# Prompt attention inside the key-value expansion, and sample attention with its two key halves on two column halves

**Trace summary.** The page is one execution under the profiler, slowest core; times in us unless marked ns, Lnnn a source line. Parts: engine busy times, 40 slices in busy tenths (PEclk is TensorE's granted clock), DMA queues, the critical chain, the costliest instruction groups (busy, mean ns, idle before and its releaser), DMA issues.

```text
span 3618.2 us, 54195 instructions
## 1 busy us (share of the span) xinstructions
PE 3264.6 (90%) x22046; PEld 3005.8 (83%) x22046; DVE 1618.7 (45%) x1742; ACT 1148.5 (32%) x1129; POOL 134.7 (4%) x147
## 2 busy tenths in 40 slices
PE   5999659979999999999887877888999999999987
PEld 4998537669999999999887854334999999999987
DVE  4655345645444444444555322111554444444444
ACT  2333411113333333343342223221333333423333
POOL 2000000002000000000010000000100000000002
PEclk9999856679999999999998866998999999999998
DMA  4545200115455555555443211214555555555542
GB/s 127 162 129 154 92 12 25 49 48 166 151 164 166 168 164 162 163 165 168 130 137 105 68 53 30 76 52 114 154 153 163 163 164 166 168 163 162 164 138 85
DMA packets 454679, 456.20 MB, mean 126 GB/s; under 512 B 22217, under 2 KB 440074, under 8 KB 453981
## 3 DMA queue, kind: packets, MB, share of 16 engines
q1 hardware_dynamic: 454608, 455.23, 41.1%
HBM read 446.97 MB, written 8.22 MB: 126 GB/s over the span
## 4 chain that ended last, share of the span: by engine, by line
PE 84%; DVE 7%; ACT 4%; issue 3%; DMA 1%; SPq 0%; POOL 0%; ACTq 0%; DVEq 0%; POOLq 0%
PE ps L1154 81%; PE ps L1161 2%; ACT Wh L1184 2%; DVE Wl L1508 1%; DVE acc L1605 1%; DVE Al L1531 0%; DVE TT L1781 0%; DMA W<-in_w_in_a 0%; DVE kpT L2007 0%; SPq L466 0%; ACT sc L1427 0%; DMA gw<-in_lru_wi 0%; DVE hT L1535 0%; POOL ssacc L2061 0%; ACT ckT L1454 0%
## 5 line engine op out<-in xcount | busy, mean ns | idle before, releaser
L1508 DVE TENSOR_TENSOR Wl<-W,Wh 128x2048 fp32r<-128x2048 f32 (+2 forms) x408 | 910.3, 2233 | 1114.9 <-ACT Wh L1184 1099.1
L1184 ACT ACTIVATE Wh<-W 128x2048 fp32r<-128x2048 f32 (+2 forms) x408 | 758.1, 1860 | 1227.8 <-PE ps L1154 1208.5
L1154 PE MATMUL ps<-Ah,Wh 128*128 128x288 f32 x3344 | 991.4, 296 | 33.3 <-DVE Wl L1508 27.9
L1154 PE MATMUL ps<-Al,Wh 128*128 128x288 f32 x3344 | 990.0, 296 | 0.0
L1154 PE MATMUL ps<-Ah,Wl 128*128 128x288 f32 x3344 | 990.0, 296 | 0.0
L1154 PE MATMUL ps<-Bh,Wh 128*128 128x288 f32 x2704 | 799.2, 296 | 11.5 <-DVE Bl L1822 10.3
L1154 PE MATMUL ps<-Bh,Wl 128*128 128x288 f32 x2704 | 799.9, 296 | 0.0
L1154 PE MATMUL ps<-Bl,Wh 128*128 128x288 f32 x2704 | 799.9, 296 | 0.0
L1154 PEld LDWEIGHTS ps<-Ah,Wh 128*128 128x128 f32 x3344 | 629.9, 188 | 38.2 <-DVE Wl L1508 27.8
L1154 PEld LDWEIGHTS ps<-Al,Wh 128*128 128x128 f32 x3344 | 630.5, 189 | 0.5
L1154 PEld LDWEIGHTS ps<-Ah,Wl 128*128 128x128 f32 x3344 | 629.8, 188 | 0.3
(11 more groups left out here) (392 smaller groups left out, 2679.7 us busy)
## 6 DMA issues: line engine op xcount, KB each, us to landing
W<-in_w_up SPq DMA_DIRECT2D x128, 1024.0 KB, 5.6
W<-in_w_down SPq DMA_DIRECT2D x128, 1024.0 KB, 5.3
W<-in_w_in_a SPq DMA_DIRECT2D x48, 1024.0 KB, 5.4
W<-in_w_ple_gate SPq DMA_DIRECT2D x32, 1024.0 KB, 5.3
W<-in_w_out_a SPq DMA_DIRECT2D x16, 1024.0 KB, 5.4
CK<-in_cache_ckv SPq DMA_DIRECT2D x64, 256.0 KB, 2.5
W<-in_w_o_c SPq DMA_DIRECT2D x16, 1024.0 KB, 5.4
W<-in_w_ukv SPq DMA_DIRECT2D x12, 1024.0 KB, 5.6
```

Source lines behind the costliest of these rows:

```text
L1154: return m.nc.tensor.matmul(out, w, x, start=start, stop=stop)
L1184: last = A(x, w, ACT.Copy)
L1508: last = TT(low, w, f(high), SUB)
```

**Starting point.**

| | before |
|---|---|
| time, median of three runs | 3619.72 us (3614.05 to 3621.49) |
| span of the profiled execution | 3618.2 us |
| TensorE busy in the span | 3264.6 us (90%) |
| VectorE, ScalarE, GpSimd busy | 1618.7, 1148.5, 134.7 us |
| share of TensorE in the chain that ended last | 84% |
| stretch of expansion | 2010 to 2106 us |
| stretch of prompt attention | 2106 to 2244 us |
| stretch of sample attention | 2244 to 2507 us |

**Computes.**

```python
# prompt: 16 heads, 256 tokens, ckv [256, 512], kpe [256, 64]
k_nope = einsum('bsc,chn->bshn', ckv, w_uk)
v      = einsum('bsc,chv->bshv', ckv, w_uv)
s = (einsum('bqhn,bkhn->bhqk', qn, k_nope) + einsum('bqhr,bkr->bhqk', qp, kpe)) * MLA_SCALE
o = einsum('bhqk,bkhv->bqhv', softmax(where(causal, s, -inf)), v)
# samples: 8 of 4 tokens, 16 heads (64 rows each), 1024 cached tokens by a page table, then the new tokens
q_lat = einsum('bthn,chn->bhtc', q_nope, w_uk) * MLA_SCALE
def online(carry, ck, kp, mask):
    m, l, acc = carry
    s = einsum('bhtc,bkc->bhtk', q_lat, ck) + einsum('bhtr,bkr->bhtk', q_rot, kp)
    m_new = maximum(m, max(s, -1)); pr = exp(s - m_new[..., None]); corr = exp(m - m_new)
    return m_new, l * corr + sum(pr, -1), acc * corr[..., None] + einsum('bhtk,bkc->bhtc', pr, ck)
o = einsum('bhtc,chv->bthv', acc / l[..., None], w_uv)
```

**Patch.** Expansion and prompt attention become one unrolled sequence: while pair i of heads is expanded, the scores, transposes and values of pair i-1 are put between its products, with keys and values in two buffers each and without the copies to fixed buffers (GpSimd has no part any more). The first sample's pages are transposed among the last pair's attention.

The samples become one unrolled sequence of eight. The 1024 keys of a sample are two halves of 512. Scores of one half go to partitions 0 to 63, of the other to 64 to 127 of one bank, by matmuls on columns 0 to 63 or 64 to 127 of TensorE, issued in turn; the rope part of both is one product with a block-diagonal query. Each half has its own maximum and sum; a small product swaps them between the halves, and a factor for each half is computed from them. The values are accumulated in two halves in the same way, scaled on the way out, and added when they are transposed, by a product with a stacked identity. VectorE and ScalarE share the copies of the transposed pages. The projection of the latent result goes to four groups of 32 columns in turn. Cached pages and the later weight blocks are loaded in another order.

```diff
@@ tensor_program: expansion and prompt attention
-    pe.wait_ge(m.kv_ev, 9)
-    with pe.Fori(0, 8) as t:
-        pe.wait_ge(m.pa_stage, 2 * t + 2)
...
+    def prompt_scores(i):
+        pe.wait_ge(m.kv_kc, i + 1)
+        for u in range(2):
+            qp, kp = m.qp[64 * u:64 * u + 64, i, :], m.kpe[64 * u:64 * u + 64, :]
+            for c0, at, n in ((0, 0, 128), (128, 128, 256)):
+                mm(ps[:, 5 + u, at:at + n], m.qn[:, 2 * i + u, c0:c0 + 128], m.kno[:, i % 2, u, 0:n], True, False)
+                last = mm(ps[:, 5 + u, at:at + n], qp[:, c0:c0 + 128], kp[:, 0:n], False, True)
+            last.then_inc(m.pa_s, 1)
...
+    for i in range(8):
...
+        last.then_inc(m.kv_t, 1)
+        if i:
+            prompt_scores(i - 1)
...
+        last.then_inc(m.kv_k, 1)
+        if i:
+            pe.wait_ge(m.kv_vc, i)
...
+        last.then_inc(m.slot_used, 1)
+        if i:
+            prompt_turned(i - 1)
+            pe.wait_ge(m.kv_ev, i)
...
+        last.then_inc(m.kv_q, 1)
+        if i:
+            prompt_values(i - 1)
@@ tensor_program: samples
-            for k in range(4):
-                mm(o, ql[k], ck[:, k, :], k == 0, False)
-            last = mm(o, qr, kp, False, True)
+    def scores(s):
...
+        mm(ps[:, 3, :], m.QB[:, s, :], m.kpT[:], True, False)
+        for k in range(4):
+            q = m.qlat[:, k, s].rearrange("p h t -> p (h t)")
+            for c in range(2):
+                last = mm(ps[64 * c:64 * c + 64, 3, :], q, m.ckT[:, k, 512 * c:512 * c + 512], False, k == 3)
+        last.then_inc(m.sa_s, 1)
+    def halves_swapped(s):
+        pe.wait_ge(m.sa_l, s + 1)
+        pe.wait_ge(m.sa_kc, min(s + 2, BS))
+        mm(ps[:, 2, 0:2], m.swap[:], m.st[:, s % 2, 0:2], True, True).then_inc(m.sa_sw, 1)
+    def values(s):
...
+        mm(ps[0:64, 6, :], m.PTn[0:NS, :], m.ckn[0:NS, :], True, False)
+        for j in range(4):
+            for c in range(2):
+                last = mm(ps[64 * c:64 * c + 64, 6, :], m.PT[:, 128 * j + 64 * c:128 * j + 64 * c + 64],
+                          m.CK[s % 4][:, 4 * c + j, :], j == 0 and c == 1, j == 3)
+        last.then_inc(m.spv_mm, 1)
+    def latent_turned(s):
...
+            last = mm(ps[:, 7, 64 * k:64 * k + 64], m.acc64[:, 128 * k:128 * k + 128], m.fold[:], True, True)
+    for s in range(1, BS):
+        page_columns(s)
+        rope_columns(s)
+        probs_turned(s - 1)
+        new_scores(s)
+        halves_swapped(s - 1)
+        if s >= 2:
+            latent_turned(s - 2)
+        scores(s)
+        values(s - 1)
@@ tensor_program: projection of the latent result
-            last = mm(ps[0:NS, h // 4, 128 * c:128 * c + 128], m.accT[:, i, h, :], m.W[:, j, 128 * h:128 * h + 128],
+            c, g = h // 4, h % 4
+            last = mm(ps[32 * g:32 * g + 32, 0, 128 * c:128 * c + 128], m.accT[:, i, h, :],
@@ vector_program: what joins the two halves of a sample
+        V.tensor_copy(w[:, 2:4], ps[:, 2, 0:2]).then_inc(m.sa_nt, 1)
+        dve.wait_ge(m.sa_nt, s + 1)
+        TT(w[:, 5:6], w[:, 0:1], w[:, 2:3], ALU.min).then_inc(m.sa_both, 1)
...
+        own.after(TT(w[:, 8:9], w[:, 1:2], w[:, 6:7], MUL))
+        own.after(STT(w[:, 9:10], w[:, 3:4], w[:, 7:8], w[:, 8:9], MUL, ADD))
+        own.after(V.reciprocal(w[:, 10:11], w[:, 9:10]))
+        TT(w[:, 11:12], w[:, 10:11], w[:, 6:7], MUL).then_inc(m.sa_f, 1)
```

More of the change, by code:

```diff
@@ L365, in memory @@
     m.c = at("c", o + 8 * T1, [8, NT])
[L366 to L375, removed]
+    m.qlat = at("qlat", o, [4, BS, HM, TS])
+    m.mx2 = at("mx2", o + 8192, [4, 4])
+    m.fold = at("fold", o + 8192 + 64, [64])
+    m.swap = at("swap", o + 8192 + 64 + 256, [128])
+    assert 8192 + 64 + 256 + 512 <= 8 * T1
+    m.QB = at("QB", o + 8 * T1, [BS, 128])
     o += 16 * T1
@@ L600, in sync_program @@
     wk = a["w_ukv"][0].rearrange("(k p) n -> p k n", p=128)
-    with sp.Fori(0, 2) as t:
-        for i in range(4):
-            load(S_UKV, i, t, wk[:, :, ds(t * 2048 + 512 * i, 512)], lambda x: x.rearrange("p (k n) -> p k n", k=4))
+    for i in range(4):
+        load(S_UKV, i, 0, wk[:, :, 512 * i:512 * i + 512], lambda x: x.rearrange("p (k n) -> p k n", k=4))
     sp.wait_ge(m.ctok_done, BASE["ctok_done"] + 6)
@@ L609, in sync_program @@
     small(a["kpe_s"][0].rearrange("b t n -> (b t) n"), m.ctok[0:NS, 2, 512:576], m.o_c)
+    for i in range(4, 8):
+        load(S_UKV, i, 0, wk[:, :, 512 * i:512 * i + 512], lambda x: x.rearrange("p (k n) -> p k n", k=4))
     wk4 = a["w_ukv"][0].rearrange("(k p) (h g n) -> p k h g n", p=128, h=HM, g=2)
     cache_pages(sp, m, a)
-    sp.wait_ge(m.spv_mm, 6)
     for i in range(4):
+        sp.wait_ge(m.spv_mm, 6 + i // 2)
         load(S_OV, i, 0, wk4[:, i, :, 1, :], lambda x: x.rearrange("p (h n) -> p h n", h=HM))
@@ L630, in cache_pages @@
     sp.wait_ge(m.l_pg, 16)
[L632 to L649, removed]
+    for s in range(BS):
+        r = s % 4
+        if s == 0:
+            sp.wait_ge(m.slot_used, S_KPE + 2)
+        elif s == 1:
+            sp.wait_ge(m.split_done, S_UKV + 6)
+        elif s == 2:
+            sp.wait_ge(m.split_done, S_UKV + 8)
+        elif s == 3:
+            sp.wait_ge(m.pa_o, 8)
+        else:
+            sp.wait_ge(m.spv_mm, s - 3)
+        for n in range(NPG):
+            page = sp.value_load(m.pgs[0:1, NPG * s + n:NPG * s + n + 1], min_val=0, max_val=ck.shape[0] - 1)
+            sp.dma_start(m.CK[r][:, n, :], ck[ds(page, 1), :, :].rearrange("g p n -> (g p) n")
+                         ).then_inc(m.cache_full[r], 16)
+            sp.dma_start(m.KP[r][:, n % 4, n // 4, :], kp[ds(page, 1), :, :].rearrange("g p n -> (g p) n")
+                         ).then_inc(m.cache_full[r], 16)
 def tensor_program(pe, m):
     mm, tr = pe_matmul(m), pe_transpose(m)
-    pe.sem_inc(m.pa_o, 1)
     ps = m.ps
@@ new lines, in prompt_turned, with prompt_values @@
+    def prompt_turned(i):
+        for u in range(2):
+            pe.wait_ge(m.pa_p, 2 * i + u + 1)
+            for g in range(3):
+                last = tr(ps[:, 5 + u, 128 * g:128 * g + 128], m.sc2[:, u, 128 * g:128 * g + 128], 128)
+            last.then_inc(m.pa_t, 1)
+    def prompt_values(i):
+        pe.wait_ge(m.kv_vc, i + 1)
+        if i:
+            pe.wait_ge(m.patt_out, i)
+        for u in range(2):
+            pe.wait_ge(m.pa_tc, 2 * i + u + 1)
+            v0, v1 = (m.vtok[:, i % 2, c, 128 * u:128 * u + 128] for c in range(2))
+            o = ps[:, 7, 256 * u:256 * u + 256]
+            mm(o[:, 0:128], v0, m.PT2[:, u, 0:128], True, True)
+            mm(o[:, 128:256], v0, m.PT2[:, u, 128:256], True, False)
+            last = mm(o[:, 128:256], v1, m.PT2[:, u, 256:384], False, True)
+        last.then_inc(m.pa_o, 1)
@@ new lines, in tensor_program @@
+    for i in range(8):
+        j = ring(S_UKV, i) % 2
+        wh = m.Wh[:, j, :].rearrange("p (k h g n) -> p k h g n", k=4, h=2, g=2)
+        wl = m.Wl[:, j, :].rearrange("p (k h g n) -> p k h g n", k=4, h=2, g=2)
+        pe.wait_ge(m.split_done, S_UKV + i + 1)
+        for h in range(2):
+            for k in range(4):
+                mm(ps[:, h, 128 * k:128 * k + 128], wh[:, k, h, 0, :], m.identr[:], True, False)
+                last = mm(ps[:, h, 128 * k:128 * k + 128], wl[:, k, h, 0, :], m.identr[:], False, True)
+        last.then_inc(m.kv_t, 1)
+        if i:
+            prompt_scores(i - 1)
+        for h in range(2):
+            for k in range(4):
+                last = products(ps[:, 2, 256 * h:256 * h + 256], wh[:, k, h, 0, :], wl[:, k, h, 0, :],
+                                m.ckh[:, k, 0:SEQ], m.ckl[:, k, 0:SEQ], k == 0, k == 3)
+        last.then_inc(m.kv_k, 1)
+        if i:
+            pe.wait_ge(m.kv_vc, i)
+        for c in range(2):
+            o = ps[:, 3, 256 * c:256 * c + 256]
+            for k in range(4):
+                xh, xl = m.ckh[:, k, 128 * c:128 * c + 128], m.ckl[:, k, 128 * c:128 * c + 128]
+                mm(o, xh, wh[:, k, :, 1, :], k == 0, False)
+                mm(o, xh, wl[:, k, :, 1, :], False, False)
+                last = mm(o, xl, wh[:, k, :, 1, :], False, k == 3)
+        last.then_inc(m.slot_used, 1)
+        if i:
+            prompt_turned(i - 1)
+            pe.wait_ge(m.kv_ev, i)
+        pe.wait_ge(m.kv_tc, i + 1)
+        for h in range(2):
+            for k in range(4):
+                last = mm(ps[:, 4, 128 * h + 32 * k:128 * h + 32 * k + 32], m.wukT[:, h, 128 * k:128 * k + 128],
+                          m.qn[:, 2 * i + h, SEQ:NT], True, True)
+        last.then_inc(m.kv_q, 1)
+        if i:
+            prompt_values(i - 1)
@@ new lines, in page_columns, with rope_columns @@
+    def page_columns(s):
+        pe.wait_ge(m.cache_full[s % 4], 256 * (s // 4) + 256)
+        for n in range(NPG):
+            if n >= 2:
+                pe.wait_ge(m.sa_odd if n % 2 else m.sa_even, 4 * s + n // 2)
+            for k in range(4):
+                last = tr(ps[:, n % 2, 128 * k:128 * k + 128], m.CK[s % 4][:, n, 128 * k:128 * k + 128], 128)
```

(227 more changed lines are left out.)

280 lines of the change are left out of this document (70 added, 210 removed).

**Predicted.** TensorE was taken to bound the stretch, unevenly. 234 + 263 = 497 us becomes about 300, and 6 more: 3,620 - 200 = 3,420, or 3,430 us with some weight on partial overlap; range 3,390 to 3,490.

**Outcome.** The edit saved 6.4% of the run time.

| | before | after |
|---|---|---|
| time, median | 3618.97 us (3614.05 to 3621.49) | 3386.33 us (3375.43 to 3391.63) |
| ratio | 1 | 0.9358, interval 0.9339 to 0.9376 |
| span of the profiled execution | 3618.2 us | 3373.6 us |
| TensorE busy in the span | 3264.6 us (90%) | 3098.2 us (92%) |
| first product of the expansion to first product of the output projection | 519.17 us | 287.63 us |

The kernel is 232.6 us faster. The stretch that the change touches is 231.5 us shorter, so all of the gain lies there.

A forecast was written before the change was run, and what follows sets the result against it.

The forecast's parts named there:

- both mechanisms: Expansion and attention: one pair's softmax hides behind the next pair's expansion; samples: scores and values overlap as pairs on two column halves.
- discount: Sample attention: some weight on column halves that overlap only in part, moving the total from 3,420 to 3,430 us.
- 145 us for expansion with attention inside: Expansion and prompt attention, eight pairs: 123 us near full clock, 184 at the present clock, 145 taken, against 234.
- Sample attention: 155 us forecast: Eight samples: about 19 us each with overlapping halves, 155 us with start and tail, against 263.
- the likelier case: Sample attention: column halves truly overlap, scores and values fall to about 4.5 us each, about 19 us a sample.
- The fallback: Sample attention: halves served one after the other, near 26 us a sample and 215 us in all.
- The projection: 6 us forecast: Output projection, as the prediction calls it: its 15.54 us drop by about 6.
- the weight transfers start early enough: Weight and cache transfers: said to start early enough; no size given.
- The way to slower: Sample attention: no overlap, shape changes drain TensorE before a longer chain, 35 us a sample, 3,640 us; slower given 0.02.
- about 11 us a pair of heads: Expansion with prompt attention: VectorE has about 11 us of work per pair and should not bind.
- 497: Expansion with prompt attention plus sample attention before the change, 234 + 263 us; forecast to become about 300.
- the forecast's rounding: Whole kernel: 497 us becoming about 300, and 6 more, was taken as 200 us off 3,620.

**Why the prediction was right in kind and short in size.**

The forecast was 3,430 us with a range of 3,390 to 3,490; 3386.33 was measured, just under the range. The direction and both mechanisms were right; two terms were sized too large and a discount was wrong.

The changed stretch runs from the first product of the key-value expansion to the first product of the output projection. A record is one entry of TensorE in the trace.

**Main cause.** The changed stretch fell from 519.2 to 287.6 us because TensorE, which bounds it, waits almost nowhere now, is granted full clock, and works on two key halves at once. In the six middle turns of expansion and attention it was busy for 93.33 of 93.33 us at a granted clock of 1.00, where it had 0.82 and 0.54; a pair of heads takes 15.45 us in place of 29.25. A sample's turn takes 17.53 us in place of about 31.

**The term that failed: 145 us for expansion with attention inside.** The prediction gave 123 us for dense work at full clock, 184 for the clock as before, and took 145 "since waits fall short of vanishing". They vanished. From the first product to the last scores it took 125.5 us, and what was left of the last pair, about 2 us, went in among the first sample's pages: about 127.5 us, 4.5 above the figure for full clock. The step that failed is the 22 us that were put on top of it for waits.

The rows split the 106 us that were saved here. Windows of expansion and prompt attention, before and after (start:end, length, TensorE busy, weight loads, VectorE, ScalarE, GpSimd; granted clock; share of DMA, GB/s), then what TensorE waited for in its prompt attention before (us in total, times, longest):

```profile
2010.10:2244.00 233.90, 185.33 (x912) 150.95 (x912) 64.71 (x150) 65.83 (x126) 4.93 (x8) 0.65 0.12 32
```

```profile
1997.32:2122.81 125.49, 125.49 (x895) 111.02 (x896) 63.72 (x155) 44.47 (x92) 0.00 (x0) 0.97 0.26 74
```

```profile
PE ps L1154 <- ACT qp L1422: 24.7, 8, 3.1
PE ps L1161 <- DVE sc L1976: 19.2, 16, 2.2
```

Before, TensorE was idle for 48.6 us, 24.7 of them for the copies to fixed buffers, which are gone, and 19.2 for the softmax, which is hidden. It is idle no more. The other 58 us are the 912 records, as many as before, which took 185.3 us and now take about 127.5 at the higher clock.

Two runs show how the two parts hang together. With the waits of the kernel before filled by idle products, order, copies and waits unchanged, the clock rose to 1.00 in the settled turns of its attention, and its stretch became 27.2 us shorter, though the idle products take time of TensorE themselves: the clock follows the waits, and it alone is worth that much. With the attention of the kernel after put back directly behind its own pair, the stretch grew by 40.2 us: 20.7 us of TensorE waiting for the softmax, and the rest products at a clock of 0.83. The clock is in both sizes, so they are not two parts of a sum. What the copies and the loop are worth by themselves wasn't run alone.

In the expansion of the kernel before, four idle products a turn left the clock at 0.85 and the time at 93.25 us; with eight a turn it was 0.95, and the 96 us became 85.3 with the idle products in them. Each is the reading of one execution.

**Sample attention: 155 us forecast, about 145 measured.** That the halves overlap was the likelier case, at 19 us a sample; it was 17.5. The fallback was also well placed: with the halves kept apart by a small product over the whole array a sample took 25.3 us, against the 26 of the forecast. That run loses 61.8 us of the stretch, some 57 of them the overlap itself. The other half of the 118 us saved in this stage (two ends of a loop, where a sample's values stood alone; four rope transposes in place of eight; copies shared by two engines) was not taken apart by runs. The windows of the stage, before and after, say this much:

```profile
2244.00:2506.90 262.90, 219.82 (x829) 98.66 (x830) 36.11 (x107) 60.14 (x113) 0.02 (x1) 0.90 0.26 70
```

```profile
2124.87:2269.77 144.90, 136.93 (x786) 71.62 (x787) 50.95 (x151) 41.61 (x96) 0.00 (x0) 1.00 0.40 111
```

TensorE's idle time fell from 43.1 to 8.0 us, so 35 us of the gain are waits. The prediction had taken this stage as nearly all TensorE. Some 26 us of busy time beyond the overlap went as well, with the clock that rose from 0.90 to 1.00 and with products that are gone; their shares stay open.

**The discount.** The sum came to 3,420, and 10 us were added for halves that overlap only in part. They overlap in full: sixteen records take 3.65 us when the halves are issued in turn, and the eight of one half, kept apart from the other, take 3.65 us alone. Issued one half after the other the sixteen took 5.42 us, and the stretch was 28.4 us longer. The Trainium skill, "TensorEngine Tiling (Array Packing)", section Key Properties, says that different tiles of the array can load weights and multiply in parallel; this trace agrees, with those numbers.

**The projection: 6 us forecast, 7.2 measured, by another way.** Its records went from 15.54 to 3.70 us, but the stretch up to the first product of the output projection only from 22.4 to 15.2. A wait of 7.87 us for output weights has come in between, which the prediction dismissed by saying that the weight transfers start early enough: the transfer that is waited for starts only when half of the projection's records are through. With the column groups issued one after the other the records took 8.06 us, 4.4 more, and the way to the output projection was only 2.5 us longer.

**The way to slower** (halves that don't overlap, an array drained at every change of shape, a longer chain in front of the next scores, 3,640 us in all) didn't show: the scores waited 0.3 us in all for the swapped maxima. VectorE, which was put at about 11 us a pair of heads, had 8.1 by the rows of before ((27.66 + 37.05) / 8), and 8.4 after; it bound nothing there, as forecast.

Summed from the rows: 497 became 272.5 us and not 300, that is 27.5 less; the projection gave 1.2 more, and the discount of 10 wasn't due. 3,430 - 38.7 is 3,391, at the upper edge of the measured runs (3375.43 to 3391.63); another 3 us went in the forecast's rounding, 203 to 200.

**What to carry to other kernels.**

Where TensorE's clock falls with its waits, as here to 0.54, an exposed wait costs twice: its own length, and the slower work around it. Price the interleaved version at the clock of dense rows, if its products can fill every wait. Products that use half the columns of TensorE should be issued in turn with products on the other half; eight records of one half took as long as sixteen in turn (3.65 us), and the order costs nothing. When a stage gets much shorter, look for the transfers that its length had been hiding.

**What the runs showed of the hardware.**

- Products on different columns seem to start out of their order in the queue. Eight records of 512 columns on one half of the columns took 3.65 us alone, one every 0.43 us; sixteen, with the halves in turn, took 3.65 us as well. With one half issued wholly after the other, sixteen took 5.42 us. If no product could start before all earlier ones had started, at best one pair would overlap, and 15 x 0.43 = 6.4 us would be needed. That they run ahead is concluded from these times; the trace doesn't show it product by product. The Trainium skill, "TensorE: Matmul & The Clock Gate", section The mechanism, says that products keep their order in start and end; this measurement differs from it, and for products on different column halves the measurement decides. With a small product over the whole array between the halves they took 3.65 us each, so nothing ran ahead of it.
- The start of the changed stretch moves by up to 18 us between executions, with the granted clock of an earlier stage that the change doesn't touch. In the profiles of all kernels here, that clock was 0.65 or 0.66 where the stretch began at 2010 to 2012 us (four of them), 0.68 to 0.70 where it began at 1997 to 2005 us (three), and 0.71 where it began at 1994 to 1995 us (two). Why it differs stays open. Windows of that stage (columns as above), of the kernel before, of the kernel after, and of its variant with the two key halves kept apart; the expansion began at 2010.10, 1997.32 and 1993.86 us in them:

```profile
400.00:800.00 400.00, 295.68 (x1335) 216.02 (x1334) 200.67 (x437) 72.71 (x148) 0.00 (x0) 0.65 0.12 33
```

```profile
400.00:800.00 400.00, 296.23 (x1447) 222.72 (x1446) 203.26 (x439) 77.02 (x150) 0.00 (x0) 0.69 0.13 36
```

```profile
400.00:800.00 400.00, 294.16 (x1471) 223.56 (x1470) 205.19 (x440) 77.88 (x152) 0.55 (x1) 0.71 0.13 36
```

A difference of 10 us between two kernels is therefore read from the stretch, not from the total of single executions.
